# Row-maximum scores of attention: the high half of the keys alone, over 64 partitions

## What was changed

The raw scores are made from the high halves alone: `q_twice` and `k_one` on their first 64 partitions, in place of 128 partitions of `q_twice` and `k_both`. Their wait is for `k_high`, which ScalarE raises, in place of `k_lowered`, which GpSimd raises. The row maximum is thus that of slightly different scores; `shift` subtracts it from the same scores as before and divides by the sum of what results. Nothing else is changed.

```diff
                 if n == 0:
                     pe.wait_ge(q_high, qs_by[i] + x.first_q)
-                    pe.wait_ge(k_lowered, ks_by[i] + x.first_k)
+                    pe.wait_ge(k_high, ks_by[i] + x.first_k)
                 if at >= 2:
                     pe.wait_ge(max_read, at - 1)
-                qt = lambda t: q_twice[:, x.q, t * P:(t + 1) * P]
+                qt = lambda t: q_twice[0:HD, x.q, t * P:(t + 1) * P]
                 if kind == "small":
                     for t in range(ST):
-                        nc.tensor.matmul(scores[:, bank, t * 32:t * 32 + x.pad], qt(t), k_both[:, x.k, 0:x.pad],
+                        nc.tensor.matmul(scores[:, bank, t * 32:t * 32 + x.pad], qt(t), k_one[0:HD, x.k, 0:x.pad],
                                          start=True, stop=True)
...
                     n = (t + 1) * P if x.kind == "causal" else min(S, x.keys)
-                    mm = nc.tensor.matmul(scores[:, bank, 0:n], qt(t), k_both[:, x.k, 0:n], start=True, stop=True)
+                    mm = nc.tensor.matmul(scores[:, bank, 0:n], qt(t), k_one[0:HD, x.k, 0:n], start=True, stop=True)
...
                         w = x.keys - S
-                        mm = nc.tensor.matmul(scores[:, bank, u * w:(u + 1) * w], qt(t + u), k_both[:, x.k, S:x.keys],
+                        mm = nc.tensor.matmul(scores[:, bank, u * w:(u + 1) * w], qt(t + u), k_one[0:HD, x.k, S:x.keys],
                                               start=True, stop=True)
```

## What the kernel has to compute

```python
def masked_softmax(s, mask):
    s = jnp.where(mask, s.astype(jnp.float32), -jnp.inf)
    m = jnp.max(s, axis=-1, keepdims=True)
    m = jnp.where(jnp.isfinite(m), m, 0.0)
    e = jnp.exp(s - m)
    d = jnp.sum(e, axis=-1, keepdims=True)
    return e / jnp.where(d > 0, d, 1.0)

def attend(q, k, v):
...
        s = jnp.einsum('bqhgd,bkhd->bhgqk', qblk, k, preferred_element_type=jnp.float32) * scale
        p = jax.nn.softmax(s, axis=-1).astype(v.dtype)
        return jnp.einsum('bhgqk,bkhe->bqhge', p, v)
```

## Baseline

| | |
|---|---|
| median of three runs | 3707.83 us (3704.88 to 3708.19) |
| profiled execution: time, span | 3707.83 us, 3706.0 us |
| TensorE matmul busy | 3090.8 us, 83% |
| VectorE, ScalarE, GpSimd busy | 61%, 38%, 30% |
| mean granted TensorE clock | 0.898 |

### Profiler output for the unedited kernel

How to read it: one execution, slowest core, us unless ns; L and a number is a source line. 1 busy time by engine, 2 the same in 40 slices (tenths; PEclk the granted TensorE clock), 3 DMA queues, 4 the chain that set the end, 5 groups by cost and what they waited for, 6 DMA issues and landing times. The chain is left out here.

```text
span 3706.0 us, 42758 instructions
## 1 busy us (share of the span) xinstructions
PE 3090.8 (83%) x15076; PEld 2324.1 (63%) x15076; DVE 2262.0 (61%) x3979; ACT 1394.7 (38%) x2491; POOL 1099.5 (30%) x781
## 2 busy tenths in 40 slices
PE   6868889997968888999588888553599999998997
PEld 4735668875844567878367755442566677666664
DVE  3136533365315634347464453697999999988887
ACT  2234433312215433321233443212666666665211
POOL 0021100000002100000000210344788888888663
PEclk9968999998975999999799989776599999999998
DMA  3330123352431012335125012103599999999996
GB/s 129 115 102 3 35 68 96 112 182 94 157 99 38 1 57 85 96 123 190 48 100 156 22 36 69 53 28 125 159 373 381 387 407 406 378 369 370 404 409 258
DMA packets 206835, 622.42 MB, mean 168 GB/s; under 512 B 31504, under 2 KB 65072, under 8 KB 200752
## 3 DMA queue, kind: packets, MB, share of 16 engines
q1 hardware_dynamic: 132912, 351.47, 27.6%
q0 software_dynamic: 73728, 268.47, 19.0%
HBM read 599.02 MB, written 20.84 MB: 167 GB/s over the span
## 5 line engine op out<-in xcount | busy, mean ns | idle before, releaser
L110 PE MATMUL psum<-sbuf 128*128 128x512 f32 (+1 forms) x2704 | 1015.6, 376 | 185.1 <-POOL sbuf L1988 83.6
L111 PE MATMUL psum<-sbuf 128*128 128x512 f32 (+1 forms) x2704 | 950.9, 352 | 0.0
L112 PE MATMUL psum<-sbuf 128*128 128x512 f32 (+1 forms) x2704 | 950.0, 351 | 0.0
L110 PEld LDWEIGHTS psum<-sbuf 128*128 128x128 f32 x2704 | 519.5, 192 | 292.8 <-POOL sbuf L1988 85.6
L111 PEld LDWEIGHTS psum<-sbuf 128*128 128x128 f32 x2704 | 519.8, 192 | 100.3 <-issue 35.2
L112 PEld LDWEIGHTS psum<-sbuf 128*128 128x128 f32 x2704 | 518.5, 192 | 67.8
L1206 POOL TENSOR_TENSOR sbuf<-sbuf 64x768 fp32r<-64x768 f32 (+2 forms) x22 | 29.2, 1326 | 1680.4 <-ACT sbuf L1152 1680.4
L2184 PE MATMUL psum<-sbuf 128*128 128x512 f32 x1024 | 487.0, 620 | 16.1 <-DVE sbuf L2360 16.1
L2133 POOL DMA_INDIRECT sbuf<-peer_u,sbuf x256 | 391.3, 1528 | 64.5 <-issue 47.2
L2312 DVE CUSTOM_DVE_ANT_0 sbuf<-sbuf 128x1024 f32<-128x1024 f32 x256 | 376.6, 1497 | 38.4 <-DMA sbuf<-peer_u,sbuf 37.5
L2319 DVE SCALAR_TENSOR_TENSOR sbuf<-sbuf 128x1024 f32<-128x1024 f32 x252 | 339.7, 1386 | 31.8 <-DMA sbuf<-peer_v,sbuf 31.3
(11 more groups left out here) (276 smaller groups left out, 4692.9 us busy)
## 6 DMA issues: line engine op xcount, KB each, us to landing
sbuf<-peer_ut SPq DMA_DIRECT2D x128, 512.0 KB, 8.3
sbuf<-peer_v SPq DMA_DIRECT2D x128, 512.0 KB, 6.8
sbuf<-w_ffn SPq DMA_DIRECT2D x88, 512.0 KB, 3.6
sbuf<-w_mod SPq DMA_DIRECT2D x24, 1024.0 KB, 5.1
sbuf<-w_down SPq DMA_DIRECT2D x16, 1408.0 KB, 6.3
sbuf<-w_fm SPq DMA_DIRECT2D x38, 512.0 KB, 4.4
sbuf<-w_out SPq DMA_DIRECT2D x24, 512.0 KB, 3.6
sbuf<-w_tm SPq DMA_DIRECT2D x10, 1024.0 KB, 5.8
```

The lines of the kernel that those rows point to most:

```text
L110: nc.tensor.matmul(acc, w_high(k), x_high(k), start=(k == 0), stop=False)
L111: nc.tensor.matmul(acc, w_high(k), x_low(k), start=False, stop=False)
L112: mm = nc.tensor.matmul(acc, w_low(k), x_high(k), start=False, stop=(k == kt - 1))
```

## Expected

The prediction took TensorE as the busiest engine in the attention stages, kept its busy time and took only the shorter wait off: 3707.8 - 2.8 = 3705 us, with a range of 3695 to 3713 us.

## Timing with the edit

Change in run time: +1.7%.

The changed kernel takes 3770.39 us (3768.41 to 3776.58, four runs) against 3706.59 us (3704.88 to 3708.19): 1.0173 times as long, 95% interval 1.0158 to 1.0187. It is 64 us slower. The profiled execution of the changed kernel is longer still, with a span of 3793.8 us at a mean granted clock of 0.881 (0.886 to 0.891 in the timed ones), so totals read from it are some 25 us high, and a group's mean length mixes instructions at full granted clock with more of them at half.

The account below looks back on a forecast made before the run.

Parts of the forecast that it names:

- the raw matmuls' length should stay: Raw matmuls in the attention stages: halving the partitions leaves their length as it was; nothing is taken from TensorE's busy time.
- The rival that each of some 320 raw matmuls makes TensorE drain: Raw matmuls: going from 128 to 64 partitions and back drains TensorE's pipeline, 27 us, giving 3735 us; slower had chance 0.16.
- the early wait is worth 2 x 1.4 = 2.8 us: Starts of the second block's two attentions: first raw matmul about 1.4 us earlier in each; nothing in first block or steady state.
- the 4.5 us that were put down to GpSimd: TensorE's idle time ahead of the raw scores, waiting for GpSimd's rest of the keys; 3.35 us at the second block's first attention.

## Afterwards

### Why the prediction was wrong

It forecast 3705 us, within 3695 to 3713; it was 3770.

**The main cause** is that a matmul over 64 partitions breaks TensorE's stream, and one over 65 does not. With the raw matmuls over 65 partitions in place of 64, and nothing else of substance changed, the kernel takes 3697.87 us in place of 3770.39. Around a 64-partition matmul the weights are not loaded ahead: in the place looked at in the second block's first attention, the load that with 65 starts together with the matmul before it starts 0.33 us later. At full granted clock the step from the start of one matmul to the start of the next grows from 40 to 161 ns on the way in from a small mask matmul, and from 233 to 424 ns on the way out of a 512-wide one. Summed over 586 such steps that is, as an estimate, 64 us of an engine that sets the pace in these stages (busy for 91% to 97% of three of the four attentions). The Trainium skill, TensorEngine Tiling (Array Packing), Key Properties, says that switching the tiling mode drains TensorE, and its section When to Use Tiling puts contractions of up to 64 under row tiling. The trace agrees as far as the steps into and out of the 64-partition matmuls are longer; that a mode is switched there is not shown. Two of them in a row lose as well (117 to 223 ns), where by that rule nothing would be switched, so a drain at the switch is not the whole of it. Why weights aren't loaded ahead between two of them is not settled.

**That the raw matmuls' length should stay, as matmuls over 65 partitions go with their columns, failed, and it is the step that decided.** Nothing was put down for TensorE's busy time; the narrower matmul costs 73 us (3783.34 against 3710.66 us when it is made with the old wait). The rows of 65 partitions were read as if they stood for all narrower matmuls. They stand on the other side of the step: down to 65 the reading holds (513 ns for the wide raw matmuls over 65 partitions, 501 over 128), at 64 it doesn't. The trace before had no matmul of 64 partitions with neighbours like these, but it had a warning that was passed over: the first block's matmuls of values over 31 partitions (L964). From the start of two of them to the matmul behind them it took 1.90 us, with two over 128 partitions 1.71 us, 512 columns and half the full granted clock (0.50) in both:

```profile
249.07 1.97 PE L964 MATMUL psum<-sbuf 31*65 31x512 f32 x2
250.97 0.69 PE L975 MATMUL psum<-sbuf 65*128 65x65 f32 x4
```

```profile
350.88 1.92 PE L964 MATMUL psum<-sbuf 128*65 128x512 f32 x2
352.59 0.63 PE L1491 MATMUL psum<-sbuf 128*128 128x256 f32 x1
```

**The rival that each of some 320 raw matmuls makes TensorE drain, at 85 ns each or 27 us in all,** pointed the right way, to time lost around each narrow matmul, and was too small. The price was taken once per matmul; it is paid on both sides, about 0.10 us going in and 0.12 us coming out, so some 64 us in place of 27. Whether the loss is a drain stays open, and the 85 ns were the gap between two other lengths, of 128 and of 65 partitions, and not a measure of it.

**That the early wait is worth 2 x 1.4 = 2.8 us, and nothing in the steady state, was too small by far.** The kernel that keeps 128 partitions and has only the early wait takes 3691.48 us, 19 us less than the kernel before on the same chip. The wait did end last in the middle of the stage as well. The timeline of the kernel before, second block's first attention, shows one of two such places:

```profile
2069.89 0.72 POOL L1220 TENSOR_TENSOR sbuf<-sbuf 128x256 f32<-128x256 f32 x1 [16.40 <-DVE sbuf L1098]
...
2071.17 0.73 POOL L1220 TENSOR_TENSOR sbuf<-sbuf 128x256 f32<-128x256 f32 x1 [0.56 <-DVE sbuf L1098]
...
2071.85 1.80 POOL L1206 TENSOR_TENSOR sbuf<-sbuf 64x768 fp32r<-64x768 f32 x1
...
2073.75 0.76 PE L896 MATMUL psum<-sbuf 128*128 128x512 f32 x1 [4.29 <-issue]
```

GpSimd makes the rest of the keys (L1206) only after its two additions (L1220), which wait for VectorE; the raw matmul starts 0.10 us after that rest is done, and TensorE has then stood idle for 4.29 us. The profile calls the cause "issue", as it does where it finds no releaser; the row of 8.6 us "issue" ahead of the raw matmuls was this wait, twice, and the prediction passed over it and counted only the 4.5 us that were put down to GpSimd. With the early wait alone the idle time ahead of these matmuls falls from 14.5 to 5.5 us and the stage from 120 to 105 us. The rest of the gain in that stage goes with a higher granted clock (0.93 in place of 0.89), and what of it is clock and what idle time is not separated.

**The clock** was not part of the sum. In the profiled execution of the changed kernel the granted clock of the second block's last attention falls to 0.71, from 0.92, and that stage is 40 us longer, half of the 80 us by which the four attentions grow. This does not go with 64 partitions as such: that execution was some 25 us longer than the timed ones, and with 64 partitions and the old wait the same stage was at 0.88, as it was with 65 partitions, and 14 us longer than with 65. The first two attentions and the last, first with 64 partitions and the old wait, then with 65 (length of the stage first, granted clock third from the end):

```profile
225.00:454.00 229.00, 208.97 (x928) 121.63 (x928) 117.84 (x284) 96.89 (x171) 44.52 (x38) 0.80 0.06 17
1128.00:1355.00 227.00, 205.50 (x928) 119.84 (x928) 118.34 (x284) 96.80 (x171) 44.23 (x38) 0.81 0.06 17
...
2199.00:2314.00 115.00, 109.39 (x338) 51.79 (x338) 41.12 (x82) 46.87 (x77) 13.61 (x10) 0.88 0.11 29
```

```profile
223.00:438.00 215.00, 187.93 (x928) 115.62 (x928) 122.62 (x285) 96.59 (x171) 45.10 (x38) 0.79 0.07 18
1109.00:1326.00 217.00, 190.37 (x928) 116.93 (x928) 120.45 (x287) 96.58 (x171) 45.30 (x38) 0.78 0.07 18
...
2136.00:2237.00 101.00, 96.62 (x338) 54.53 (x337) 40.93 (x82) 46.80 (x77) 13.66 (x10) 0.88 0.12 33
```

In all three the clock is no lower with 64 partitions, and the stage is 10 to 14 us longer: the loss does not need a lower clock. What the clock adds in the timed runs (mean granted clock 0.886 to 0.891 in the changed kernel, 0.891 to 0.898 with 65 partitions) is not separated, nor is what made it fall. A theory that the chip grants less because half the rows of the array are in use fell as well, with the 3697.87 us of 65 partitions and the 3694.03 us of 96, 31 of them zeros.

So the change was two changes: an earlier wait that gives 19 us, and a narrower matmul that costs 73 us. Together these make 54 us, and 64 were measured; the interval of the 73 us, 60 to 91 us, is wide enough for the difference.

### What to carry to other kernels

Before narrowing a matmul's contraction to 64 partitions or fewer among wider ones, look at the start-to-start steps and at where the next weight load begins: here 65 partitions, the 65th a row that was there already, kept the stream (3697.87 us), and 64 broke it (3770.39 us). A row of a near shape prices another shape only as far as both are handled alike, so look for a row of the very form. And idle time that the profile puts down to "issue" is to be followed to the semaphore in the code: an engine's queue of work in order (here GpSimd's additions ahead of its subtractions) can hold back a wait that by its place in the program was met long ago.

### What the runs showed of the hardware

Not expected: between 64 and 65 partitions there is a step of 72.5 us in the whole kernel (3770.39 against 3697.87 us), while from 65 over 96 to 128 the times, 3697.87, 3694.03 and 3691.48 us, have overlapping intervals. The 31 or 63 partitions of zeros cost nothing that could be measured. The Trainium skill, TensorE: Matmul & The Clock Gate, section Step-by-step: what each phase is for, says that weight loads are pulled ahead of matmuls in flight when their row groups don't conflict or the load goes to the background weight buffer. The traces show loads ahead with 65 and 128 partitions (the load and the matmul before it both at 2074.19 us, and both at 2079.18 us in the kernel before) and not around matmuls of 64 (0.33 us apart).
